# A router computed tile by tile inside the output stage, with the norm applied by token

### What does this kernel compute?

```python
x = x + g_m * (mixed @ w_out)
h = _rms(x, norm_ffn) * (1.0 + sc_f) + sh_f
x = x + g_f * _moe(h, ...)

def _moe(h, w_router, b_router, w_gu, b_gu, w_dn, b_dn):
    logits = hf @ w_router + b_router
    top_val, top_idx = lax.top_k(logits, 4)
    gates = jax.nn.softmax(top_val, axis=-1)
    # each expert e, for its tokens in blocks of 128 rows:
    gu = xb @ w_gu[e] + b_gu[e]
    g, u = minimum(gu[:, :1024], 7), clip(gu[:, 1024:], -7, 7)
    out = ((u + 1.0) * (g * sigmoid(1.702 * g))) @ w_dn[e] + b_dn[e]
    # y[token] += gate * out
```

### What was edited?

The norm's gain is applied to each tile as it is made, without the root; logits and turns are made from these tiles in the output stage, one tile behind the dense matmuls. VectorE adds the squares of the tiles, and TensorE sums only two tiles of them at the end, as columns by token. The root is applied by token to the rows and to the logits; the shift enters as a row added to all tokens, and its product with the router's weights as a row of the logits. The four experts are chosen for all 512 tokens at once, the places are counted in bfloat16, and four stores replace one. The bias sum is made with rounded operands in three parts (96 rows) and placed in expert 0, behind the first half of its up projection. `slot_of` is gone: places count from 1.

```diff
...
             pe_modulation(pe, 2, ada)
             pe.wait_ge(S["mix"], 16)
+            pe_router_rows(pe)
             for tile in range(DK):
                 pe_dense(pe, "out", tile // 2, tile % 2, lambda k: mixedT[:, k, :])
                 if tile:
-                    pe_square(pe, SQ["x1"] + tile - 1, ones, psum[5], start=tile == 1, stop=False)
-            pe_square(pe, SQ["x1"] + DK - 1, ones, psum[5], start=False)
+                    pe_router_tile(pe, tile - 1)
+            pe_router_sums(pe)
+            pe_router_tile(pe, DK - 1)
         def act_mix(act):
             for tile in range(DK):
...
                             for i in range(4):
                                 act_square(act, SQ["ssd"] + 4 * g + i, yT[:, 4 * g + i, :])
                             act_rsqrt(act, RS["ssd"] + g)
+            act_router_load(act)
+            act.wait_ge(S["sh_dup"], 4)
+            for q in range(2):
+                act.wait_ge(S["sh_turn"], q + 1)
+                act.activation(sh_row[:, 512 * q:512 * q + 512], psum[3 + q][:, :], ACT.Copy, scale=1.0).then_inc(S["sh_row"], 1)
             for tile in range(DK):
                 act.wait_ge(S["x1"], tile + 1)
                 act_square(act, SQ["x1"] + tile, xT[:, tile, :])
-            act_rsqrt(act, RS["x1"])
+                act.activation(hT[:, tile, :], xT[:, tile, :], ACT.Copy, scale=gain_f[:, tile:tile + 1]).then_inc(S["hf"], 1)
+                if tile:
+                    act_router_tile(act, tile - 1)
         def dve_mix(dve):
             for tile in range(DK):
...
                     dve_later_ada(dve, 2 * j + 1)
             dve_modulation(dve, 2)
             dve.wait_ge(S["mod"], 3)
+            dve_router_rows(dve)
             for tile in range(DK):
+                if tile:
+                    dve_sum_squares(dve, tile - 1)
                 d = DENSE["out"] + tile
                 dve.wait_ge(S["dense"], d + 1)
                 dve.scalar_tensor_tensor(out=xT[:, tile, :], in0=psum[6 + d % 2][:, :], scalar=mod[:, 16 + tile:17 + tile],
...
+        def dve_router_rows(dve):
+            dve.tensor_scalar(one_plus[:, :], mod[:, 32:40], 1.0, None, ALU.add).then_inc(*dstep.up())
+            dve.wait_ge(S["mix"], 16)
+            dve.tensor_copy(sh_dup, mod[:, 24:32].unsqueeze(2).to_broadcast([P, DK, P])).then_inc(S["sh_dup"], 1)
+            dve.wait_ge(*dstep.now())
+            dve.tensor_tensor(gain_f, one_plus[:, :], V("norm_ffn", 0, DK), ALU.mult).then_inc(S["sh_dup"], 1)
...
+            dve.wait_ge(S["sh_turn"], 3)
+            dve.tensor_tensor(c_row, psum[1][:, 0:E], V("b_router", 0, E), ALU.add).then_inc(S["c_row"], 1)
+        def pe_router_rows(pe):
+            pe.wait_ge(S["sh_dup"], 1)
+            for q in range(2):
+                turn(pe, psum[3 + q], [sh_dup[:, 4 * q + i, :] for i in range(4)], ident).then_inc(S["sh_turn"], 1)
+            pe.wait_ge(S["router_in"], 16)
+            mm(pe, psum[1][:, 0:E], [(sh_dup[:, k, :], w_router[:, k, :]) for k in range(DK)]).then_inc(S["sh_turn"], 3)
+        def pe_router_tile(pe, k):
+            pe.wait_ge(S["hf"], k + 1)
+            for t in range(TT):
+                ins = pe.matmul(psum[0][:, t * E:(t + 1) * E], hT[:, k, t * P:(t + 1) * P], w_router[:, k, :],
+                                start=k == 0 and t == 0, stop=k == DK - 1 and t == TT - 1)
+            if k == DK - 1:
+                ins.then_inc(S["log_mm"], 1)
+            if k == 1:
+                pe.wait_ge(S["c_row"], 1)
+            if k >= 2:
+                pe.wait_ge(S["hd_copy"], k - 1)
+            turn(pe, psum[2 - k % 2], [hT[:, k, t * P:(t + 1) * P] for t in range(TT)], ident).then_inc(S["hd_turn"], 1)
+        def pe_router_sums(pe):
+            pe.wait_ge(S["sq_mm"], SQ["x1"] + DK - 1)
+            pe.wait_ge(S["sq"], SQ["x1"] + DK)
+            for t in range(TT):
+                here = slice(t * P, (t + 1) * P)
+                ins = mm(pe, psum[5][:, t:t + 1], [(sum_sq[:, here], ones[:, 0:1]),
+                                                   (sq[:, (SQ["x1"] + DK - 1) % 2, here], ones[:, 0:1])])
+            ins.then_inc(S["sq_mm"], 1)
+        def act_router_tile(act, k):
+            act.wait_ge(S["hd_turn"], k + 1)
+            act.activation(h_tok[:, :, k * P:(k + 1) * P], psum[2 - k % 2][:, :].rearrange("p (a b) -> p a b", a=TT),
+                           ACT.Copy, scale=1.0).then_inc(S["hd_copy"], 1)
+        def dve_sum_squares(dve, k):
+            n = SQ["x1"] + k
+            dve.wait_ge(S["sq"], n + 1)
+            if k == 0:
+                dve.tensor_copy(sum_sq[:, :], sq[:, n % 2, :]).then_inc(S["sq_mm"], 1)
+            else:
+                dve.wait_ge(S["sq_mm"], n)
+                dve.tensor_tensor(sum_sq[:, :], sum_sq[:, :], sq[:, n % 2, :], ALU.add).then_inc(S["sq_mm"], 1)
         def pe_router(pe):
...
+                mm(pe, psum[3][:, t * E:(t + 1) * E],
+                   [(counters[:, 0, :], top_b[:, t, :])] + [(counters[:, 1, :], top_b[:, s, :]) for s in range(t)])
+            mm(pe, psum[3][:, TT * E:(TT + 1) * E], [(counters[:, 1, :], top_b[:, s, :]) for s in range(TT)]
+               ).then_inc(S["place_mm"], 1)
         def act_router(act):
             for i in range(2):
                 act.dma_start(b_raw[E * i:E * i + E, :], io["b_gu"][0]).then_inc(S["b_w_in"], 16)
-            act.dma_start(b_dn, io["b_dn"][0]).then_inc(S["b_w_in"], 16)
...
+            for i in range(3):
+                act.dma_start(b_dn_raw[E * i:E * i + E, :], io["b_dn"][0]).then_inc(S["b_dn_in"], 16)
+            act.wait_ge(S["rs_v"], RS["x1"] + 1)
+            act.activation(rs_col[:, 1, :], var_col, ACT.Sqrt).then_inc(S["rs_y"], 1)
+            act_router_tile(act, DK - 1)
             for t in range(TT):
...
+                act.wait_ge(S["h_row"], t + 1)
+                act.dma_start(h_dram[t * P:(t + 1) * P, :], h_tok[:, t, :]).then_inc(S["h_out"], 16)
+            act.wait_ge(S["top_sub"], 1)
+            act.activation(gate_e, gate_e, ACT.Exp).then_inc(S["top_exp"], 1)
+            act.wait_ge(S["b_dn_in"], 48)
+            act.activation(b_dn_3, b_dn_raw, ACT.Copy).then_inc(S["b_w_hi"], 1)
             act.wait_ge(S["b_w_raw"], 1)
             act.activation(b_w, b_raw, ACT.Copy).then_inc(S["b_w_hi"], 1)
         def dve_router(dve):
-            dve.tensor_scalar(one_plus[:, :], mod[:, 32:40], 1.0, None, ALU.add).then_inc(*dstep.up())
-            y = dve_rsqrt(dve, RS["x1"], SQ["x1"] + DK, psum[5][:, :], D, EPS)
-            dve_scale_x(dve, "norm_ffn", y, S["hf_raw"])
-            dve.wait_ge(S["b_w_in"], 48)
-            dve.tensor_scalar(b_raw[:, D:2 * D], b_raw[:, D:2 * D], 1.0, None, ALU.add).then_inc(S["b_w_raw"], 1)
+            y = rs_col[:, 0, :]
+            dve.wait_ge(S["sq_mm"], SQ["x1"] + DK)
+            dve.tensor_scalar(var_col, psum[5][:, 0:TT], 1.0 / D, EPS, ALU.mult, ALU.add).then_inc(S["rs_v"], 1)
+            dve.wait_ge(S["rs_y"], RS["x1"] + 1)
+            dve.reciprocal(y, rs_col[:, 1, :]).then_inc(*dstep.up())
+            dve.wait_ge(*dstep.now())
...
+            dve.wait_ge(S["hd_copy"], DK)
+            dve.wait_ge(S["sh_row"], 2)
+            for t in range(TT):
+                dve.scalar_tensor_tensor(out=h_tok[:, t, :], in0=h_tok[:, t, :], scalar=y[:, t:t + 1], in1=sh_row,
+                                         op0=ALU.mult, op1=ALU.add).then_inc(S["h_row"], 1)
             dve.wait_ge(S["log_mm"], 1)
...
+            dve.wait_ge(S["c_row"], 1)
             for t in range(TT):
...
+                dve.scalar_tensor_tensor(out=logits[:, t, :], in0=psum[0][:, t * E:(t + 1) * E], scalar=y[:, t:t + 1], in1=c_row,
+                                         op0=ALU.mult, op1=ALU.add).then_inc(*dstep.up())
+            dve.wait_ge(*dstep.now())
+            for t in range(TT):
+                dve.max(best_r[:, t, :], logits[:, t, :]).then_inc(*dstep.up())
+            dve.wait_ge(*dstep.now())
+            dve_top_experts(dve)
             dve.wait_ge(S["place_mm"], 1)
...
+            dve.wait_ge(S["top"], 2)
+            dve.scalar_tensor_tensor(out=place.rearrange(FLAT), in0=psum[3][:, 0:TT * E], scalar=1.0, in1=top.rearrange(FLAT),
+                                     op0=ALU.add, op1=ALU.mult).then_inc(S["slot"], 1)
+            dve.wait_ge(S["slot"], 2 * TT + 1)
+        def dve_top_experts(dve):
+            kth, best = (best_r[:, :, i:i + 1].to_broadcast([P, TT, E]) for i in (EK - 1, 0))
+            dve.tensor_tensor(top, logits, kth, ALU.is_gt).then_inc(*dstep.up())
+            dve.tensor_tensor(equal, logits, kth, ALU.is_equal).then_inc(*dstep.up())
+            dve.wait_ge(*dstep.now())
+            dve.tensor_tensor_scan(taken_equal.rearrange(FLAT), equal.rearrange(FLAT), equal.rearrange(FLAT), 0.0, ALU.add, ALU.bypass
+                                   ).then_inc(*dstep.up())
+            dve.tensor_reduce(wanted, top, AX.X, ALU.add).then_inc(*dstep.up())
+            dve.wait_ge(*dstep.now())
...
```

(151 more changed lines are left out.)

19 lines of the change are left out of this document (2 added, 17 removed).

### Where does the old version spend its time?

How to read it: one execution, slowest core, us unless ns; L and a number is a source line. 1 busy time by engine, 2 the same in 40 slices (tenths; PEclk the granted TensorE clock), 3 DMA queues, 4 the chain that set the end, 5 groups by cost and what they waited for, 6 DMA issues and landing times. The chain is left out here.

```text
span 2879.9 us, 28198 instructions
## 1 busy us (share of the span) xinstructions
PE 2598.3 (90%) x10576; PEld 1824.9 (63%) x10576; DVE 1754.5 (61%) x2439; ACT 1326.8 (46%) x1828; POOL 90.7 (3%) x52
## 2 busy tenths in 40 slices
PE   4998869989987999999999999999967999989877
PEld 2443335434444777777777777777756988766656
DVE  3347855332115788888888888888874254436653
ACT  2442232220013666666676666666644352325652
POOL 0000000000001000000000000000120000000000
PEclk8998879999986999999999999999987999999988
DMA  7120000234413899999999999999992332332210
GB/s 261 59 73 30 29 15 22 88 109 151 139 57 113 316 366 359 355 361 361 358 358 366 356 357 365 360 358 360 379 340 74 103 117 75 87 95 73 63 48 37
DMA packets 200733, 575.62 MB, mean 200 GB/s; under 512 B 14760, under 2 KB 118312, under 8 KB 164304
## 3 DMA queue, kind: packets, MB, share of 16 engines
q1 hardware_dynamic: 176128, 515.93, 48.6%
q10 hardware_dynamic: 17552, 32.66, 3.1%
q0 software_dynamic: 6912, 25.17, 2.8%
HBM read 552.73 MB, written 20.99 MB: 199 GB/s over the span
## 5 line engine op out<-in xcount | busy, mean ns | idle before, releaser
L1576 DVE TENSOR_TENSOR rounded_ring<-ring,rounded 128x1024 fp32r<-128x1024 f32 x448 | 522.4, 1220 | 27.4 <-ACT rounded L1570 23.0
L1474 PE MATMUL bank<-rounded 128*128 128x512 f32 x1408 | 455.9, 405 | 3.6 <-DVE rounded L1612 3.6
L1570 ACT ACTIVATE rounded<-ring 128x1024 fp32r<-128x1024 f32 x448 | 438.8, 1060 | 1.9 <-DMA ring<-in_w_dn 1.5
L1476 PE MATMUL bank<-rounded 128*128 128x512 f32 x1408 | 436.1, 391 | 0.0
L1474 PEld LDWEIGHTS bank<-rounded 128*128 128x128 f32 x1408 | 260.6, 189 | 79.4 <-issue 19.1
L1476 PEld LDWEIGHTS bank<-rounded 128*128 128x128 f32 x1408 | 265.1, 188 | 57.3
L1576 DVE TENSOR_TENSOR rounded_end<-work,rounded 128x1024 fp32r<-128x1024 f32 x256 | 296.3, 1219 | 4.2 <-ACT rounded L1570 4.1
L1479 PE MATMUL bank<-rounded_ring,rounded 128*128 128x512 f32 x896 | 277.3, 391 | 0.0
L139 PE MATMUL bank<-h_hi,w_hi 128*128 128x512 f32 x576 | 238.4, 414 | 26.4 <-DVE y_lo L2622 13.7
L1570 ACT ACTIVATE rounded<-work 128x1024 fp32r<-128x1024 f32 x256 | 249.9, 1057 | 8.0 <-DMA work<-in_w_dn 8.0
L139 PE MATMUL bank<-h_hi,w_lo 128*128 128x512 f32 x576 | 226.8, 394 | 0.0
(11 more groups left out here) (308 smaller groups left out, 3541.0 us busy)
## 6 DMA issues: line engine op xcount, KB each, us to landing
ring<-in_w_gu SPq DMA_DIRECT2D x192, 1024.0 KB, 6.7
work<-in_w_gu SPq DMA_DIRECT2D x64, 1024.0 KB, 5.8
work<-in_w_dn SPq DMA_DIRECT2D x64, 1024.0 KB, 6.9
ring<-in_w_dn SPq DMA_DIRECT2D x64, 1024.0 KB, 7.0
ring<-in_a_w_in SPq DMA_DIRECT2D x24, 1024.0 KB, 5.2
ring<-in_w_ada SPq DMA_DIRECT2D x17, 1024.0 KB, 5.7
expert_rows<-work ACTq DMA_DIRECT2D x32, 512.0 KB, 6.5
ring<-in_w_in SPq DMA_DIRECT2D x15, 1024.0 KB, 5.2
```

The lines of the kernel that those rows point to most:

```text
L1474: pe.matmul(bank[:, :], lo, w_hi[:, n * 512:(n + 1) * 512], start=first, stop=False)
L1476: pe.matmul(bank[:, :], hi, w_hi[:, n * 512:(n + 1) * 512], start=False, stop=False)
L1570: act.activation(e_w_hi[h % E_HALVES], w, ACT.Copy).then_inc(S["e_hi"], 1)
L1576: dve.tensor_tensor(w_lo, w, e_w_hi[h % E_HALVES].bitcast(F32), ALU.subtract).then_inc(S["e_lo"], 1)
```

### How long did it take before?

| what | value |
|---|---|
| median of three runs | 2884.69 us |
| profiled execution, its own time | 2882.11 us |
| its span | 2879.9 us |
| PE / DVE / ACT busy over the span | 90% / 61% / 46% |
| 755 to 835 us (output stage): PE busy, granted clock, DMA | 76.23 of 80 us, 0.94, 69 GB/s |
| 835 to 950 us (router, first expert): PE busy, granted clock, DMA | 78.10 of 115 us, 0.66, 121 GB/s |
| 1100 to 1800 us (experts): PE busy, granted clock, DMA | 680.19 of 700 us, 1.00, 360 GB/s |
| a VectorE pass over 128x1024 float32 (L1576), mean | 1220 ns |
| a VectorE pass over 128x128 float32 (L1396) | 0.29 us |
| a float32 square's sum on PE in the output stage (L369, two records) | 1.02 us shown, next work starts 0.86 us later |
| four bfloat16 matmuls of a pick (L139), from the first start | 0.24 us |
| first gather of token rows: the rows fetched, issue to landing | 4.3 us |

### Did it help?

Faster: a run takes 1.2% less time than it did.

The changed kernel takes 2849.0 us (median of 4 runs, 2848.43 to 2851.38) against 2884.92 us before: the ratio is 0.9883, with a 95% interval of 0.987 to 0.9896. That is 35.9 us faster, 6 us more than predicted.

The account below looks back on a forecast made before the run. A serial chain from the output stage to the first expert matmul was taken to bound the kernel; 43 us go, 14 come back, 29 to 30 remain: 2855 us, range 2842 to 2869.

Parts of the forecast that it names:

- the loss at 14: Output stage and expert 0: added work and waits there give back 14 us of the gain.
- An earlier first expert counts in full: Expert weights stream almost without a pause, so an earlier first expert matmul was counted at its full worth.
- 43 us go from the chain: Between the output stage's end and the first expert matmul, 74 us apart, the chain was to lose 43 us.
- the logits: Behind the output stage: the 64 logit records leave the chain, 13.8 us gained.
- the choice of experts: Between logits and count: choosing once for all tokens takes an estimated 5 us instead of 16, 11 gained.
- the count: After the choice: counting in bfloat16 takes about 1.2 instead of 6.2 us, 5 gained.
- the places: In the chain before the first expert: two more us gained for the places.
- the bias sum less the exposed gather: Float bias matmuls, 14.0 us, leave the front; the first gather is exposed for about 5; 9 gained.
- the 15 us from the last tile to the logits: After the output stage: these 15 us become about 12 (add, square, last sums and root 7, four row passes 5).
- The output stage gives back 11 us: Output stage: wait for the copied shift 2 us, transposes and small records about 5, tiles 4 in all.
- Expert 0 loses about 3 us: Expert 0: the bias sum's eight VectorE passes and late bias split delay the second token tile by about 3 us.
- The clock could fall in the output stage, 2910 us: Output stage: many short matmuls lower TensorE's clock, 55 us more, about 2910; chance of slower by over 0.2%: 0.04.

### Why was the prediction right, and where its sizes were off?

The forecast was 2855 us, 30 less; measured were 35.9 less. The main cause is the one named: between the output stage's last tile and the first expert matmul lay a chain on which everything behind it waited, and it shrank from 74.3 to 26.7 us. The change lost 7.5 us of that in the output stage and 3.5 in expert 0. So the part that the change touches, from the last add of the mix to the bias matmuls that end expert 0's first up projection, took 36.8 us less in the profiled runs; what follows, 1938 us, took the same to 0.2 us. Both sides of the forecast's sum were sized too pessimistically, the gain at 43 against 47.7 and the loss at 14 against 10.9, and the two errors add up: the hit is not one by cancelling.

That 36.8 lies so near the medians' 35.9 is in part chance. Ahead of the changed part the profiled run of the changed kernel was 3.9 us later, with a granted clock of 0.86 instead of 1.00 from 680 to 700 us, so that the two profiled runs differ by 33.0 us. All five traces of kernels with the change have such a delay (2.6 to 4.8 us), the single one of the kernel before has not; whether the change causes it stays open.

- *An earlier first expert counts in full.* Right. From expert 0's bias matmuls to expert 31's the traces show 1167.3 to 1168.1 us in six kernels (the one before, the changed one, and four with a part of the change undone), whether expert 0 started 74 or 27 us behind the output stage.
- *43 us go from the chain.* Measured 47.7. Term by term, forecast and measurement: the logits 13.8 and 13.8; the choice of experts 11 and 12.5 (16.3 us to 3.8); the count 5 and 5.6 (0.56 us for fourteen bfloat16 matmuls, where 1.2 were allowed); the places 2 (given without a working) and 2.2; the bias sum less the exposed gather 9 and 9.8; the 15 us from the last tile to the logits 3 and 3.7. No term was too large.
- *The output stage gives back 11 us.* Mis-sized: 7.5. At the head, 7 were allowed for a wait and small matmuls. TensorE waited or ran small matmuls there for 6.2 us (775.3 to 781.5), and the stage lost only 4.8 of this, as the modulation's matmuls and the first dense ones met a higher clock in this run (5.79 us at 0.62 instead of 6.62 at 0.53, and 15.48 instead of 16.05 us). In the tiles 4 were allowed and 2.7 lost: a tile grew from 7.73 to 8.15 us, 0.4 instead of 0.5.
- *Expert 0 loses about 3 us.* Measured 3.5, and where the forecast had it: the first up matmul of the second token tile came 23.0 us after the first expert matmul instead of 19.7.
- *The clock could fall in the output stage, 2910 us.* It did not: the granted clock was 1.00 from 790 to 845 us.

Two parts pay for reasons that the forecast did not give. The logits are the same matmuls as before, on the engine that bounds the output stage, and still their move gains: between the dense matmuls a tile's logits and turns take 1.28 us at the full clock, behind the stage 2.46 at half. Made after the stage, and with all else of the change kept, they cost 13.9 us over the changed part (2.6 of them because the clock rose later in that run, ahead of the first tile), and the kernel took 2861.4 us. The Trainium skill ("TensorE: Matmul & The Clock Gate", section "What's actually happening") says that the half rate is the default and that activity releases it. These traces agree for the dense matmuls, which ran at 1.00 from 790 to 845 us, but 20 us in which TensorE had records of small float32 matmuls for 19.81 stayed at 0.50.

The bias sum's term was right in size, but not in its reason. The forecast credited it to the sum leaving the front of the chain; the runs show that it was worth its cheaper operands, not its place. In front but rounded it changed the part that the change touches by 0.4 us, in front and in float32 by 9.9 (2860.5 us). In expert 0 its eight passes and the late split of the up bias cost nearly what the move saves in front (6.6 against 6.9 us). This rests on one trace of each: by the medians the rounded sum in front was 5.7 us slower (2854.7 us), of which its trace has 1.0 ahead of the changed part and 2.7 behind it.

One choice for all tokens is the third large part: with the loop over four groups put back, the same part of the program is 10.0 us longer (2860.7 us), at 2.87 us a group. The logits behind the stage, the float32 bias sum in front and the loop by groups add to 33.8 of the 36.8 us, or 31.2 without the 2.6 us of the late clock. Each was undone by itself, so they need not add; what is left (the count, the places, the norm by token, less the head of the output stage) was not tried by itself.

### What carries over to other kernels?

Where one stage waits for a chain of small steps with its buffers already full, price the chain from its first to its last end, term by term, and count the shortening in full; the busy shares of the page do not show it. Where a trace shows small matmuls at the half clock and large ones at the full, try the small ones between the large, even on the engine that bounds that stage: here they took 1.28 us a tile instead of 2.46. Before a piece of work is moved behind a starting point, undo its cost and its place separately: here, by the traces of the part that changed, cheaper operands were worth 9.5 us, and the move under half a microsecond.

### What did the hardware show beside that?

With the logits and turns behind the output stage, TensorE's records covered 19.81 of 20 us at a granted clock of 0.50 while it ran float32 logits of 32 columns and 128-column turns, 96 records in a row; the same records took about half the time between dense matmuls at 1.00. The logits alone did the same in the kernel before: 64 records covered all of 850 to 863.5 us at 0.50. Being occupied, as the records count it, did not raise the clock in either stretch.

The second gather of token rows held GpSimd for 10.54 us and landed 17.2 us after its issue, in the changed kernel, while the first took 1.07 and landed after 4.5; the other kernels show the same 10.5. The turn of expert 0's second token tile waited for it for 3.49 us before the change, and for 1.23 with the rounded bias sum in front; in the changed kernel it landed at 890.2 us, while the bias sum's matmuls held TensorE until 891.5. The second gather runs while VectorE makes its passes over 128x1024 elements (873.6 to 882.8 us), but the third took 1.67 us beside the same passes, so the cause stays open; it was not tried.
